# A hybrid retention, sparse-attention and MoE layer: 14 filler matmuls ahead of the experts taken out, and the order of the last row sums changed

**Profiler page.** How to read it: one execution, slowest core, us unless ns; L and a number is a source line. 1 busy time by engine, 2 the same in 40 slices (tenths; PEclk the granted TensorE clock), 3 DMA queues, 4 the chain that set the end, 5 groups by cost and what they waited for, 6 DMA issues and landing times.

```text
span 1499.4 us, 21280 instructions
## 1 busy us (share of the span) xinstructions
PE 1458.6 (97%) x7115; PEld 1148.6 (77%) x7115; DVE 1256.0 (84%) x1146; ACT 1062.6 (71%) x1122; POOL 373.2 (25%) x267
## 2 busy tenths in 40 slices
PE   3999999999999999999999999999999999999998
PEld 1657874567888888888888888888888888888885
DVE  0576765448999999999999999899999999999997
ACT  3542335546888788887888888888888888888884
POOL 1000020102222223332222233222223332222251
PEclk9999999999999999999999999999999999999999
DMA  9556620066999999999999999999999999999994
GB/s 344 190 163 221 225 103 15 9 225 246 363 351 373 370 372 372 370 376 367 368 372 383 375 375 382 368 371 366 372 378 368 372 372 372 375 374 371 378 376 152
DMA packets 95076, 474.96 MB, mean 317 GB/s; under 512 B 23748, under 2 KB 33964, under 8 KB 42816
## 3 DMA queue, kind: packets, MB, share of 16 engines
q1 hardware_dynamic: 82656, 451.39, 77.6%
q0 software_dynamic: 12304, 22.97, 5.6%
q10 hardware_dynamic: 80, 0.13, 0.0%
HBM read 468.16 MB, written 23.09 MB: 328 GB/s over the span
## 4 chain that ended last, share of the span: by engine, by line
PE 87%; DMA 6%; ACT 3%; DVE 3%; SPq 1%; issue 1%; DVEq 0%; ACTq 0%
PE bank L1567 15%; PE bank L1570 15%; PE bank L1574 15%; PE bank L1595 6%; PE bank L1603 6%; PE bank L1596 6%; DMA area<-bias_g_parts 5%; PE bank L1372 4%; PE bank L1190 3%; PE bank L1192 3%; PE bank L1191 3%; PE bank L1543 1%; PE bank L1535 1%; PE bank L1147 1%; DVE e_lo L1790 1%; ACT e_hi L808 1%
## 5 line engine op out<-in xcount | busy, mean ns | idle before, releaser
L1790 DVE TENSOR_TENSOR e_lo<-ring,e_hi 128x2048 fp32r<-128x2048 f32 x384 | 865.2, 2286 | 63.4 <-ACT e_hi L808 62.1
L808 ACT ACTIVATE e_hi<-ring 128x2048 fp32r<-128x2048 f32 x384 | 728.0, 1919 | 209.5 <-PE bank L1574 208.4
L1567 PE MATMUL bank<-e_hi,x_hi 128*128 128x512 f32 x1024 | 403.0, 394 | 0.0
L1570 PE MATMUL bank<-e_hi,x_lo 128*128 128x512 f32 x1024 | 399.1, 390 | 0.0
L1574 PE MATMUL bank<-e_lo,x_hi 128*128 128x512 f32 x1024 | 274.0, 389 | 0.0
L1567 PEld LDWEIGHTS bank<-e_hi,x_hi 128*128 128x128 f32 x1024 | 192.2, 188 | 46.7 <-issue 7.2
L1574 PEld LDWEIGHTS bank<-e_lo,x_hi 128*128 128x128 f32 x1024 | 192.2, 188 | 40.4
L1570 PEld LDWEIGHTS bank<-e_hi,x_lo 128*128 128x128 f32 x1024 | 192.2, 188 | 39.0
L1595 PE MATMUL bank<-e_hi,act_hi 128*128 128x512 f32 x496 | 196.0, 395 | 0.0
L1596 PE MATMUL bank<-e_hi,act_lo 128*128 128x512 f32 x496 | 193.3, 390 | 0.0
L741 POOL COPY future<-routes 128x1 int32 (+1 forms) x31 | 70.3, 2269 | 366.7 <-DVE area L2094 366.7
(11 more groups left out here) (268 smaller groups left out, 1571.2 us busy)
## 6 DMA issues: line engine op xcount, KB each, us to landing
ring<-in_w_gu SPq DMA_DIRECT2D x256, 1024.0 KB, 8.9
ring<-in_w_down SPq DMA_DIRECT2D x128, 1024.0 KB, 7.9
ring<-in_ada_w SPq DMA_DIRECT2D x24, 1024.0 KB, 9.2
ring<-in_w_in SPq DMA_DIRECT2D x9, 1024.0 KB, 7.4
ring<-in_w_o SPq DMA_DIRECT2D x4, 1024.0 KB, 6.5
xs<-in_x SPq DMA_DIRECT2D x4, 512.0 KB, 5.1
ring<-in_w_in SPq DMA_DIRECT2D x8, 256.0 KB, 4.9
xn_rows<-area POOLq DMA_DIRECT2D x4, 512.0 KB, 5.0
```

Of the source, the lines that this page charges most:

```text
L808: return nc.scalar.activation(dst, src, ACT.Copy, scale=scale)
L1567: pe.matmul(bank[b][:], x_hi[:, c, :], hi, start=False, stop=False)
L1570: pe.matmul(bank[b][:], x_lo[:, c, :], hi, start=False, stop=False)
L1790: tt(e_lo[c % PARTS][:], raw(period.raw_slot(c)), e_hi[:, c % PARTS, :].bitcast(F32), ALU.subtract).then_inc(lo_ready, 1)
```

**Timings so far.**

| what | value |
|---|---|
| time, median of 3 runs | 1501.22 us (1501.16 to 1502.84) |
| profiled execution: its own time | 1501.22 us |
| profiled execution: span | 1499.4 us |
| busy PE, DVE, ACT, POOL | 97%, 84%, 71%, 25% of the span |
| mean granted TensorE clock | 0.994 |
| chain that ended last | PE 87%, DMA 6%, ACT 3%, DVE 3% |
| first expert's gate and up (L1559) begins | 352.18 us |
| last TensorE matmul ends | 1492.34 us |
| last VectorE scaling ends | 1496.90 us |

**Task.**

```python
def moe(h, router_w, router_b, w_gu, b_gu, w_down, b_down):
    ...
    def expert_block(args):
        xb, e = args
        gu = xb @ w_gu[e] + b_gu[e]
        gate, up = jnp.split(gu, 2, axis=-1)
        gate = jnp.minimum(gate, SWIGLU_LIMIT)
        up = jnp.clip(up, -SWIGLU_LIMIT, SWIGLU_LIMIT)
        glu = gate * jax.nn.sigmoid(SWIGLU_ALPHA * gate)
        return ((up + 1.0) * glu) @ w_down[e] + b_down[e]

    ys = lax.map(expert_block, (xs, block_e)).reshape(P, D) * rows_g[:, None]
    return jax.ops.segment_sum(ys, rows_tok, num_segments=N)
...
    h2 = rms_norm(x, norm2_g) * (1.0 + sc2[:, None, :]) + sh2[:, None, :]
    y = moe(h2.reshape(B * S, D), router_w, router_b, w_gu, b_gu, w_down, b_down).reshape(B, S, D)
    return x + g2[:, None, :] * y
...
    return rms_norm(x, final_g)
```

**Change tried.** Fourteen bf16 matmuls (128x128 weights, 512 columns, of zeros, into bank 0, whose result nobody reads) that stood ahead of the first expert's matmuls are gone. At the end, the two bias matmuls of tile 3 move from behind the rows of tile 2 to ahead of them.

```diff
-            for _ in range(14):
-                pe.matmul(bank[0][:], zeros[:, 0:P], zeros[:], start=True, stop=True)
             opening(0)
             pe.wait_ge(tables_ready, 1)
             steady(1)
...
-            for t in range(T - 1):
-                last_rows(t)
+            last_rows(0)
+            last_rows(1)
             bias_sum(T - 1, 0)
             bias_sum(T - 1, 1)
-            last_rows(T - 1)
+            last_rows(2)
+            last_rows(3)
```

**Predicted.** The prediction took TensorE to lie on the path at both places, its matmuls carrying almost the whole chain of waits. It summed 1501.22 + 2.1 (clock) + 1.0 (closing order) = 1504.3 us, range 1502.0 to 1505.8.

**Outcome.** Slower: a run takes 0.87% more time than it did.

The changed kernel takes 1514.97 us (median; 1511.83 to 1516.20), the kernel before 1501.19 us. The ratio is 1.0087, 95% interval 1.0068 to 1.0105: slower, by 13 to 14 us where 3.1 were forecast. The two profiled spans, 1512.9 and 1499.4 us, differ by 13.5 us.

A forecast was written before the change was run, and what follows sets the result against it.

The forecast's parts named there:

- The fillers are not on the path: Before the first expert: the 14 zero matmuls end 0.32 us before bias matmul L1559, which waits for DVE; removal advances nothing.
- The clock falls in the gap: First expert: TensorE idles some 3.3 us, then 3 to 5 us of matmuls run at half speed; 2.1 us lost.
- This loss is not won back before the end: From 352 us to the closing stage, waits run almost wholly through matmuls, so the first expert's loss stays.
- The bias pair moved ahead delays the addition of tile 2: Closing stage: the pair's 1.9 us on TensorE makes DVE's tile 2 addition wait about 1.0 us longer; end moves 1.0 us.
- TensorE's own last matmul does not move: Closing stage: with the bias pair moved ahead of tile 2's rows, TensorE's last matmul was to stay where it was.
- these two terms: Clock loss at the first expert, 2.1 us, plus the later closing additions, 1.0 us.
- The rival named: First expert: the clock holds through the gap, only the tail costs, 1502.2 us; chance of within 0.2% was 0.46.

**Why the prediction was right in direction and wrong in size.**

The main cause of the slowdown is a stop of TensorE for code in the closing stage. The kernel jumps over the branch for overfull experts, never taken with these inputs, to its closing sums. With 28 instructions fewer ahead of these (14 filler matmuls with their weight loads), TensorE executes three records of the first bias matmuls, stops for 4.75 us, and then works at the lower clock. From taking out the last expert's rows to VectorE's first addition this costs 9.8 us. That it comes from the place of the code is shown from both sides: the changed kernel with 14 matmuls of dead code in the branch takes 1504.85 us instead of 1514.97, and the kernel before, with nothing but 114 dead matmuls there, takes 1510.71 us, 0.75% (0.53 to 0.97%) more than unchanged. That the stop is a wait for a code block is inferred from these two and from when the code loads come (table below).

Step by step:

- The fillers are not on the path, so taking them out advances nothing. Right. The first expert's bias matmul began at 352.27 us, before at 352.18; it waits for VectorE's x_lo in both.
- The clock falls in the gap, the first 3 to 5 us run at half speed, and 2.1 us are lost (1.7 to 2.5). Right in mechanism, a little small. After 3.34 us without work the granted clock was 0.50 (1.2 GHz) from 352 to 358 us, and the matmuls up to the end of the first weight chunk took 5.83 us where they had taken 3.19: 2.6 us. The bounds were loose too, as half of 3 us is 1.5. The Trainium skill ("TensorE: Matmul & The Clock Gate", What's actually happening) says that the clock is set by how busy TensorE has been of late; the trace agrees, with 0.50 behind the gap and 1.00 where the fillers had run.
- This loss is not won back before the end. Right: from the first expert's bias matmul to taking out the last expert's rows, three traces without the fillers took 2.7 us more on average than three with them. Traces of one kind differ by up to 1.8 us there.
- The bias pair moved ahead delays the addition of tile 2 and, behind it, the end by 1.0 us, and TensorE's own last matmul does not move. Right: with the order alone changed, first to last addition took 8.19 us where it had taken 7.25, so 0.94 us, the addition of tile 2 waited 1.08 us for TensorE, and the whole kernel took 0.11% (0.01 to 0.20%) more; TensorE's last matmul ended 11.16 us after the first bias matmul started, as before. (In its working, 1488.5 and 1.9 make 1490.4 and not 1490.6.)
- The change costs these two terms and nothing else, 2.1 + 1.0 us. This failed, and with it the time. The sum priced the 14 matmuls as time on an engine and put their place in the program at nothing without a reason. Its range, to 1505.8 us, held only the two effects that execute. The term left out, 9.8 us, is three times the whole forecast.
- The rival named, that the clock holds through the gap, did not happen; the result lay beyond the range on the slow side.

So the direction is not pure luck: with the code stop removed by dead code, the two effects foreseen leave the kernel 0.36% (0.18 to 0.53%) slower than before, 4.65 us by the medians, inside the range. But most of the 13 to 14 us measured come from a cause that the prediction did not have.

How the 9.8 us come about: between the start of the first bias matmul and that of the first row sum lie 9.55 us instead of 1.92. Of these 7.6 more, 4.75 are the pause. In the rest the remaining nine records took 3.78 us at a clock of 0.50, where all twelve had taken 1.99 at 1.00; how much of that is the clock alone was not separated. The granted clock stood at 0.50 from 1488 to 1498 us, so from the first row sum to the first addition it took 3.89 us instead of 2.10. With the fillers out and the old order kept, the kernel took 1513.79 us with a pause of 4.30 us, and with the order alone changed there was no pause, so the new order has no part in it.

When do the code loads come? In each of the six traces queue 8, marked as an instruction queue, moves 22 transfers of 0.36 MB in all, and exactly two of them lie near the closing sums (us, placed to 0.1 by windows of that length):

| kernel | first load | closing sums begin | second load | matmuls go on after a pause |
|---|---|---|---|---|
| before | 1478.4 | 1481.18 | 1483.1 | no pause |
| order alone changed | 1477.0 | 1479.59 | 1482.8 | no pause |
| the change with 14 dead matmuls | 1481.1 | 1483.86 | 1487.2 | no pause |
| the change | 1480.8 | 1483.84 | 1487.3 | 1489.68 |
| fillers alone taken out | 1479.5 | 1482.57 | 1485.7 | 1487.96 |
| before with 114 dead matmuls | 1478.7 | 1481.68 | 1484.7 | 1487.24 |

The first load comes while TensorE still has matmuls of the last expert to do, so at most 0.58 us of "issue" is seen ahead of the sums. The second comes 4.7 to 6.5 us after the first, with or without a pause; where there is a pause, it ends 2.3 to 2.5 us after the second load begins, in all three kernels. So the late second load is nothing new: the kernel before has it too, and its sums run on across it. What the change adds, on this reading, is that the sums cannot go on without it. That queue 8 is TensorE's is inferred from this timing and from the two dead-code runs.

The Trainium skill ("Runtime: NRT & Kernel Launch", Instruction fetch mechanics) states that engines are fed with code in blocks of 16 KiB (256 instructions) and that a taken branch breaks the sequential prefetch. The transfers of 16 KB and the equal effect of 28 back and 228 forward agree with the first; two shifts alone would fit a divisor of 256 as well. The same section calls crossing a block boundary "mostly hidden"; here, right behind a jump, it was not: 4.75, 4.47 and 4.30 us in three kernels, and the measurement decides. In the code of the last expert, which runs straight on, it was hidden: the changed kernel has two loads of queue 8 between 1440 and 1475 us, and from 360 us on all of TensorE's 5.3 us of "issue" lie at the closing sums.

Still open: why the second block comes 4.7 to 6.5 us after the first. That the jump is the reason is argued from the straight stretch and was not tested with a kernel without the jump. How far a jump target must be from a block's end to be safe was not measured either.

**What to carry to other kernels.**

An instruction is also a place in the program. Taking work out or putting it in moves all code behind it, and where that code is reached by a taken jump and little work is queued, its place can matter more than the work: 28 instructions taken out ahead of it cost 9.8 us here, and dead code in a branch never taken gave it back. When a group of records that belongs together breaks up, with "issue" as the reason of the idle time, look at the instruction queue's transfers in that window before explaining it by data or semaphores, and test it with padding that never executes.

Filler matmuls in a gap of some 3 us can be worth their place: without them the next 16 matmuls (4 of the bias, 12 of weights) took 2.6 us more here.

**What was not expected of the hardware.**

- A stop in the straight-line part behind a jump, by all signs for code: 4.75, 4.47 and 4.30 us, each time after the third matmul record.
- It brings a second cost with it: TensorE's granted clock falls to 0.50 during the pause and stays there for some 8 us after the matmuls go on, so the loss up to the first addition (9.8 us) is twice the pause.
